# A hybrid decoder layer on eight cores: a value piece before the GLU's, later projections by column halves, rooms released in pairs, two output queues

**Profile.** One profiled execution on the slowest core, in us unless ns is written; L12 is line 12 of the kernel. 1 busy time (PEld: TensorE's weight loads), 2 busy tenths in 40 slices (PEclk: granted clock), 3 DMA queues, 4 the chain that ended last, 5 costly groups with the idle time before them and its releaser, 6 DMA issues.

```text
span 281.6 us, 4045 instructions; the slowest of 8 cores (278.0 to 281.6 us)
## 1 busy us (share of the span) xinstructions
PE 263.2 (93%) x1666; PEld 162.4 (58%) x1666; DVE 103.7 (37%) x158; ACT 77.4 (27%) x122; POOL 60.2 (21%) x57
## 2 busy tenths in 40 slices
PE   5399999999999999999999999999999999999970
PEld 1388445234798999734587639997674333333320
DVE  1794020012959798957546420223322001000001
ACT  2872201013643544231144500415201111000202
POOL 1000100000384899898500000000000000000001
PEclk9999999999999999999999999999999999999997
DMA  5999999999999995269996479837999999999951
GB/s 122 306 323 338 334 331 339 312 346 296 333 341 345 337 328 196 74 193 311 318 351 248 149 227 314 297 136 208 310 321 337 337 346 350 303 319 331 336 200 38
DMA packets 22385, 79.42 MB, mean 282 GB/s; under 512 B 2542, under 2 KB 2926, under 8 KB 22367
## 3 DMA queue, kind: packets, MB, share of 16 engines
q1 hardware_dynamic: 22203, 78.90, 85.5%
q10 hardware_dynamic: 164, 0.27, 0.3%
HBM read 78.90 MB, written 0.26 MB: 281 GB/s over the span
## 4 chain that ended last, share of the span: by engine, by line
PE 72%; DMA 9%; DVE 8%; POOL 4%; ACT 3%; issue 2%; SPq 1%; DVEq 0%; ACTq 0%
PE ps L1059 24%; PE ps L1022 13%; PE ps L1150 11%; DMA raw_extra<-weights 6%; PE ps L1081 5%; PE ps L1097 5%; POOL early L499 3%; DMA x_rows<-x_all 3%; PE ps L1102 3%; DVE probs L789 2%; PE ps L994 2%; DVE w_lo L740 2%; PE ps L1168 2%; PE ps L1192 1%; POOL y_rows L499 1%
## 5 line engine op out<-in xcount | busy, mean ns | idle before, releaser
L499 POOL TENSOR_TENSOR early<-u,prm 128x496 f32<-128x496 f32 x24 | 40.1, 1695 | 42.0 <-DVE u L844 34.5
L740 DVE TENSOR_TENSOR w_lo<-raw,w_hi 128x1024 fp32r<-128x1024 f32 x14 | 20.5, 1462 | 32.8 <-PE ps L1042 30.3
L1059 PE MATMUL ps<-raw,h_own 128*64 128x512 f32 x100 | 28.3, 594 | 0.0
L1150 PE MATMUL ps<-hn_hi,w_hi 128*128 128x264 f32 x128 | 26.9, 291 | 0.7 <-ACT k_sb L591 0.7
L1022 PE MATMUL ps<-w_hi,hn_hi 128*128 128x512 f32 x64 | 26.9, 420 | 0.4 <-DVE w_lo L740 0.4
L1150 PE MATMUL ps<-hn_hi,w_lo 128*128 128x264 f32 x128 | 26.1, 285 | 0.0
L1150 PE MATMUL ps<-hn_lo,w_hi 128*128 128x264 f32 x128 | 26.0, 285 | 0.0
L1022 PE MATMUL ps<-w_hi,hn_lo 128*128 128x512 f32 x64 | 25.7, 401 | 0.0
L537 ACT ACTIVATE w_hi<-raw 128x1024 fp32r<-128x1024 f32 x16 | 16.8, 1052 | 23.2 <-DMA raw<-weights 21.4
L1059 PE MATMUL ps<-raw,xs 128*64 128x512 f32 x96 | 21.9, 597 | 0.0
L1150 PEld LDWEIGHTS ps<-hn_hi,w_hi 128*128 128x128 f32 x128 | 20.0, 189 | 2.1 <-ACT k_sb L591 0.9
(11 more groups left out here) (183 smaller groups left out, 378.4 us busy)
## 6 DMA issues: line engine op xcount, KB each, us to landing
raw<-weights SPq DMA_DIRECT2D x120, 512.0 KB, 18.3
raw_extra<-weights SPq DMA_DIRECT2D x13, 512.0 KB, 14.1
x_rows<-x_all SPq DMA_DIRECT2D x4, 512.0 KB, 8.8
raw_hi<-weights SPq DMA_DIRECT2D x3, 512.0 KB, 16.9
raw_conv<-weights SPq DMA_DIRECT2D x2, 512.0 KB, 12.0
raw_own<-weights SPq DMA_DIRECT2D x2, 512.0 KB, 11.8
raw_third<-weights SPq DMA_DIRECT2D x2, 512.0 KB, 15.7
raw_q<-weights SPq DMA_DIRECT2D x1, 512.0 KB, 19.1
```

The costliest lines, as they stand in the source:

```text
L499: nc.gpsimd.tensor_tensor(products[PRODUCT_AT[i]], windows, taps, ALU.mult).then_inc(conv_mult, 1)
L740: V.tensor_tensor(lo_of(s), raw_of(s), hi_of(s).bitcast(F32), ALU.subtract).then_inc(split_lo, 1)
L1059: last = mm(ps[f * OWN:(f + 1) * OWN, bank, :], st[:, k, :], raw_of(s)[:, kk * CHUNK:(kk + 1) * CHUNK], start=start and n == 0 and kk == 0 ...
L1150: last = mm(k_ps[:, half], w, a[:, k, half], start=k == 0 and j == 0, stop=k == KT - 1 and j == 2)
```

**Old kernel.**

| | before |
|---|---|
| time, median of 2 runs | 283.64 us (283.46 to 283.83) |
| time of the profiled execution | 283.7 us |
| span of its slowest core, the profiled one | 281.6 us |
| spans of the 8 cores | 278.0 to 281.6 us |
| TensorE (PE) busy | 263.2 us, 93% |
| VectorE (DVE), ScalarE (ACT), GpSimd (POOL) busy | 103.7, 77.4, 60.2 us |
| weights and inputs read | 78.90 MB, mean 281 GB/s over the span |

**Task.**

```python
h_res = concat([meta, x])                       # 16 + 512 tokens, width 1024
hn = rms_norm(h_res, g1)
q, k, v = three projections of hn               # 16 heads of 64
fg = hn @ w_f + b_forget                        # one forget logit a head
glu_in = hn @ w_glu + b_glu                     # 2048 wide
gate_attn, gate_conv = sigmoid(hn @ w_ga), sigmoid(hn @ w_gc)
a = forgetting_attention(q, k, v, fg) @ w_attn_out
u = glu_in[..., :D] * sigmoid(glu_in[..., D:])
c = silu(layer_norm(causal_depthwise_conv(u, 31 taps)))
c = c @ w_conv_out + b_conv_out
h_res = h_res + (gate_attn * a + gate_conv * c) @ w_out
hn = rms_norm(h_res, g2)
h_res = h_res + square(relu(hn @ w_up)) @ w_down   # 1024 -> 4096 -> 1024
y = rms_norm(h_res, g3)[:, 16:]
```

**Change tried.**

- The fourth piece of the first value chunk moves ahead of the GLU's 16 pieces, in the order of loading and on TensorE; the splits and the copies of the values by ScalarE and VectorE move with it. Half of the forget gate's products now stand between the GLU's last product and the transposes of its results.
- The eight extra rooms are given to the pieces that follow the seventh key piece, one earlier than before, in pairs: TensorE signals `hn_used` inside the last keys' product, and the loads wait for that.
- AO, WO and now also the MLP's down product go by column halves in single steps, so that transposes and the start of the next unit stand between half steps. The down product has two banks in place of one.
- The last sum of squares is taken by ScalarE for one half and by VectorE for the other.
- The output's second half is written from ScalarE's DMA queue instead of SyncE's.

```diff
 _add(("v", 0), (0, 1))
 _add_unit(Q)
-_add(("v", 0), [2])
+_add(("v", 0), (2, 3))
 for _i in range(PER_CHUNK):
     for _c in range(GLU_CHUNKS):
         _add(("glu", _c), [_i])
-_add(("v", 0), [3])
 for _p in range(5):
     _add(("k", _p), [0])
 _add_unit(GA)
...
 MORE_SLOTS = [(PIECE_AT[("v", 1), 1], [CONV_SLOT]), (PIECE_AT[("v", 1), 2], [OWN_SLOT]),
-              (step_of(CO, 3), [THIRD_SLOT]), (PIECE_AT[("k", 6), 0], [HI_SLOT + splits_to("k", 5) % HI]),
-              (PIECE_AT[("k", 7), 0], [EXTRA_SLOT + _i for _i in range(EXTRA)] + [HI_SLOT + splits_to("k", 6) % HI]),
+              (step_of(CO, 3), [THIRD_SLOT]),
+              (PIECE_AT[("k", 6), 0], [HI_SLOT + splits_to("k", 5) % HI]
+               + [EXTRA_SLOT + _i for _pair in zip(range(EXTRA // 2), range(EXTRA // 2, EXTRA)) for _i in _pair]),
+              (PIECE_AT[("k", 7), 0], [HI_SLOT + splits_to("k", 6) % HI]),
               (step_of(AO, 0), [Q_SLOT]), (step_of(AO, 3), [PT_SLOT])]
...
-AO_BANKS, WO_BANKS, UP_BANKS, DOWN_BANK, SUM_BANK, GAIN_BANK, H_BANKS = (2, 3), (4, 7), (0, 2), 4, 6, 7, (1, 5)
+AO_BANKS, WO_BANKS, UP_BANKS, DOWN_BANKS, SUM_BANK, GAIN_BANK, H_BANKS = (2, 3), (4, 7), (0, 2), (4, 3), 6, 7, (1, 5)
...
                     sp.wait_ge(piece_used, FORMER_USE[s] + 1)
+                if EXTRA_SLOT <= SLOT[s] < EXTRA_SLOT + EXTRA and slot_uses(s) == 1:
+                    n = (SLOT[s] - EXTRA_SLOT) % (EXTRA // 2)
+                    if n < EXTRA // 2 - 1:
+                        sp.wait_ge(hn_used, n + 1)
+                    else:
+                        sp.wait_ge(piece_used, PIECE_AT[("k", PAIRS - 1), 0] + 1)
                 if SLOT[s] == CONV_SLOT:
...
-            for f in range(2):
-                rows = slice(f * OWN, (f + 1) * OWN)
-                sp.wait_ge(y_done[0], 1)
-                sp.wait_ge(y_done[1], 1)
-                sp.dma_start(out[:, f * CHUNK:(f + 1) * CHUNK], x_late[rows, :]).then_inc(out_done, 16)
+            sp.wait_ge(y_done[0], 1)
+            sp.wait_ge(y_done[1], 1)
+            sp.dma_start(out[:, 0:CHUNK], x_late[0:OWN, :]).then_inc(out_done, 16)
...
-            hi_until(splits_to("v", 0, 2))
+            hi_until(splits_to("v", 0, 3))
             copy_rows(Q, last_of(Q))
             high_q()
-            hi_until(splits_to("v", 0, 3))
+            keep_values(0)
+            hi_until(splits_to("k", 1))
             copy_rows("gates", LAST_GLU)
+            act.wait_ge(v_by_dve, 4)
             copy_rows("values", LAST_GLU)
-            hi_until(splits_to("k", 0))
             act.wait_ge(glu_biased, 2)
             A(ug[:, :, :], ug[:, :, :], ACT.Tanh, scale=0.5).then_inc(glu_gated, 1)
-            keep_values(0)
-            hi_until(splits_to("k", 1))
...
-            A(x_late[:, :], h_rows[:, :], ACT.Square, accum_out=t_r[:, 0:1]).then_inc(y_squared, 1)
+            A(x_late[:, 0:CHUNK // 2], h_rows[:, 0:CHUNK // 2], ACT.Square, accum_out=t_r[:, 0:1]).then_inc(y_squared, 1)
             act.wait_ge(y_summed, 1)
             act.wait_ge(y_std, 1)
             A(t_r[:, 3:4], ps[:, SUM_BANK, 0:1], ACT.Sqrt, bias=eps_rms, scale=1.0 / D).then_inc(y_std, 1)
             act.wait_ge(y_step, 1)
             act.wait_ge(y_gained, 1)
             A(x_late[:, 0:AT], scratch[:, 0:AT], ACT.Copy, scale=t_r[:, 2:3]).then_inc(y_done[0], 1)
+            act.wait_ge(y_done[0], 1)
+            act.wait_ge(y_done[1], 1)
+            nc.scalar.dma_start(out[:, CHUNK:], x_late[OWN:, :]).then_inc(out_done, 16)
...
-            lo_until(splits_to("v", 0, 2))
+            lo_until(splits_to("v", 0, 3))
             dve.wait_ge(wf_hi_s, 1)
             V.tensor_tensor(wf[:, :, F_LO:], wf_raw[:, :, :], wf[:, :, 0:H].bitcast(F32), ALU.subtract).then_inc(wf_lo_s, 1)
             dve.wait_ge(prm_in_s, 16)
             for rows in (slice(0, TAPS), slice(R_LG, R_CO + 1)):
                 V.tensor_scalar(prm[:, rows, :], prm[:, rows, :], 0.5, None, ALU.mult).then_inc(taps_halved, 1)
             dve.wait_ge(taps_halved, 2)
-            lo_until(splits_to("v", 0, 3))
+            keep_values(0)
+            lo_until(splits_to("k", 1))
 
             dve.wait_ge(piece_used, LAST_GLU + 1)
             V.tensor_copy(halo_rows, ps[:, HALO_BANK, :]).then_inc(halo_copied, 1)
-            lo_until(splits_to("k", 0))
             dve.wait_ge(small_turned, NTH_COPY["gates"] + 1)
             V.tensor_tensor(ug[:, :, HALO:], turned_own(TURN_BANK["gates"]), part(R_BGS), ALU.add).then_inc(glu_biased, 1)
             dve.wait_ge(halo_turned, 1)
@@ -843,8 +851,6 @@
             dve.wait_ge(cst_in, 16)
             V.tensor_tensor(u[:, :, 0:HALO], u[:, :, 0:HALO], valid.unsqueeze(1).broadcast_to([P, KT, HALO]),
                             ALU.mult).then_inc(u_ready, 1)
-            keep_values(0)
-            lo_until(splits_to("k", 1))
...
-            lo_until(splits_to("k", 2))
             dve.wait_ge(dec_hi_s, 1)
             dve.wait_ge(const_set, 4)
             V.tensor_tensor(dec[F_LO:F_LO + H, :], f_m, dec[0:H, :].bitcast(F32), ALU.subtract).then_inc(dec_lo_s, 1)
+            lo_until(splits_to("k", 2))
...
-            for j in range(2):
                 dve.wait_ge(h_turned, j + 1)
...
-            V.scalar_tensor_tensor(out=h_rows[:, :], in0=ps[:, DOWN_BANK, :], scalar=t_ss[:, 2:3], in1=h_rows[:, :],
-                                   op0=ALU.mult, op1=ALU.add).then_inc(y_ready, 1)
+            for j in range(2):
+                if j:
+                    dve.wait_ge(piece_used, last_of(("down", BLOCKS - 1)) + 1)
+                else:
+                    dve.wait_ge(down_half, 1)
+                cols = slice(j * CHUNK // 2, (j + 1) * CHUNK // 2)
+                V.scalar_tensor_tensor(out=h_rows[:, cols], in0=ps[:, DOWN_BANKS[j], 0:CHUNK // 2], scalar=t_ss[:, 2:3], in1=h_rows[:, cols],
+                                       op0=ALU.mult, op1=ALU.add).then_inc(y_ready, 1)
+            dve.wait_ge(y_ready, 2)
+            V.tensor_tensor_reduce(x_late[:, CHUNK // 2:], h_rows[:, CHUNK // 2:], h_rows[:, CHUNK // 2:], 1.0, 0.0, ALU.mult, ALU.add,
+                                   t_r[:, 1:2]).then_inc(late_squared, 1)
...
-            def forget_gate():
+            def forget_gate(first, end):
 
                 pe.wait_ge(wf_lo_s, 1)
                 pe.wait_ge(v_by_act, 1)
                 pe.wait_ge(v_by_dve, 1)
-                for k in range(KT):
+                for k in range(first, end):
                     for src in (hn_hi, hn_lo):
                         for h in range(2):
                             half = slice(h * HALF, (h + 1) * HALF)
                             last = mm(s_ps[0:F_LO + H, half], wf[:, k, :], src[:, k, half], start=k == 0 and src is hn_hi,
                                       stop=k == KT - 1 and src is hn_lo)
-                last.then_inc(f_done, 1)
+                if end == KT:
+                    last.then_inc(f_done, 1)
...
+            def half_step(unit, st, banks, n, j, half_done=None):
 
                 what, b = unit
-                for n in range(first, end):
-                    i = ROW_ORDER[what][n]
-                    pieces = [PIECE_AT[(what, 2 * b + f), i] for f in range(2)]
+                i = ROW_ORDER[what][n]
+                pieces = [PIECE_AT[(what, 2 * b + f), i] for f in range(2)]
+                if j == 0:
                     for s in pieces:
                         wait_landed(pe, s)
                     if unit == WO and n % 2 == 0:
                         pe.wait_ge(mixed, n // 2 + 1)
                     if unit == AO:
                         pe.wait_ge(att_s, 2 * i + 2)
-                    final = n == PER_CHUNK - 1
-                    for a, b_ in itertools.product(range(2), range(2)):
-                        j, kk = (a, b_) if final else (b_, a)
-                        k, cols = 2 * i + kk, slice(kk * CHUNK + j * CHUNK // 2, kk * CHUNK + (j + 1) * CHUNK // 2)
-                        for f, s in enumerate(pieces):
-                            last = mm(ps[f * OWN:(f + 1) * OWN, banks[j], 0:CHUNK // 2], st[:, k, :], raw_of(s)[:, cols],
-                                      start=n == 0 and kk == 0, stop=final and kk == 1)
-                            if j == 1 and kk == 1:
-                                last.then_inc(piece_used, 1)
-                        if final and j == 0 and kk == 1:
-                            last.then_inc(half_done, 1)
+                for kk in range(2):
+                    k, cols = 2 * i + kk, slice(kk * CHUNK + j * CHUNK // 2, kk * CHUNK + (j + 1) * CHUNK // 2)
+                    for f, s in enumerate(pieces):
+                        last = mm(ps[f * OWN:(f + 1) * OWN, banks[j], 0:CHUNK // 2], st[:, k, :], raw_of(s)[:, cols],
+                                  start=n == 0 and kk == 0, stop=n == PER_CHUNK - 1 and kk == 1)
+                        if j == 1 and kk == 1:
+                            last.then_inc(piece_used, 1)
+                if half_done is not None:
```

(114 more changed lines are left out.)

**Forecast.** TensorE, busy 263.2 of 281.6 us, was taken as the bound, so only waits could shrink: 0.4 + 0.6 + 0.5 + 1.5 + 0.6 = 3.6 us, less 0.4 for the convolution, net 3.2; forecast 280.4 us, range 278.7 to 282.6.

**After the run.** The edit hardly moved the run time (-0.28%).

The changed kernel took 283.46 us (median of 38 runs), the kernel before 283.72 us (37 runs). The ratio is 0.9972, without the few runs in which a whole die ran slower, and its 95% interval 0.9959 to 0.9986: faster by 0.3%, where 280.4 us and a range of 278.7 to 282.6 us had been forecast.

What follows compares the result with a forecast made beforehand.

Steps and rivals of the forecast that it cites:

- the charge of 0.4 us for the convolution's later start: At the probabilities' transposes: GpSimd starts about 5 us later, its 3.74 us idle swallows most, 0.4 us is lost.
- The strongest counter-case: GpSimd's 5 us delay passes through VectorE to TensorE's transposes, nothing gained at the weights: about 286.5 us; no separate chance given.
- The wait of 0.4 us before the forget gate: TensorE's wait before the forget gate goes, since the values are copied long before: 0.4 us saved.
- The half steps around the attention output and the output projection: Around WO, half steps partly fill TensorE's waits of 0.6 and 0.2 us: 0.6 of 0.8 us saved.
- The 1.5 us for late weights: TensorE's wait for late weights goes, as input rooms released in pairs close the third transfer hollow earlier: 1.5 us saved.
- The last square: TensorE's 1.7 us wait for the last square falls to 1.2 by early half eviction and split squares: 0.5 us saved.
- the output: At the end, the output's two issues, 1.16 us one after the other, go from two queues: about 0.6 us saved.
- the tail: The kernel's end: 0.5 us saved at the last square's wait plus about 0.6 us at the output's issues.
- All late terms: Savings after the gates: half steps 0.6, late weights 1.5, last square 0.5, output issues 0.6 us; together 3.2 us.

**Why the prediction was wrong.**

The forecast was 280.4 us, a net gain of 3.2 us; measured were 283.46 us, a ratio of 0.9972 to the kernel before.

**The step that failed: the charge of 0.4 us for the convolution's later start.** The change moves a value piece ahead of the GLU's, so GpSimd's products for the convolution start later. The reasoning was that GpSimd starts 5 us later, but idles 3.74 us soon after, so most of the delay is swallowed and only 0.4 us reaches TensorE, at the transposes of the probabilities. Half of that was right: GpSimd started at 79.9 instead of 74.6 us, and its second group of products 2.4 us later than before. But VectorE's scaling of the probabilities, which those transposes wait for, then started 1 to 2 us later relative to TensorE, and on seven cores of eight one of these scalings, beside GpSimd's products, took about 4.2 us instead of 1.2. Before, three cores had such a long one. Neither alone costs much: the kernel before and the kernel with the value piece put back have scalings of 4.3 us and waits of 0.6 us at most, and core 0 of the changed kernel had the delay with short scalings and no wait. Together they make TensorE wait 1.2 to 1.8 us on six cores and 2.4 us on the slowest, where the clock then fell to half and cost up to 1.7 us more. The step had charged 0.4 us; the slowest core paid about 4. That is the main cause of the measured outcome. It is shown from three sides: with the value piece put back and all else of the change kept the kernel took 280.1 us (ratio 0.9871); with the value piece moved and nothing else it took 285.33 us (1.0034); and with the whole change, but the scaling of the first four head pairs done by ScalarE, 279.96 us (0.9857), with no wait for the probabilities on any core.

**The metric's share.** In the profiled runs the cores' median span fell from 279.3 to 277.9 us. The sum was made on one core's trace and then called the time; but a long wait that is followed by half clock on any one of eight cores sets the slowest. In 28 of 33 runs with the change one core or more had a clock of 0.990 or lower, with a median time of 283.43 us; the other five had 281.23 us. In the eight runs of the two test kernels without the long wait no core was under 0.993, and of the 13 runs of the kernel before beside them one had a core under 0.990.

**The strongest counter-case** was the right path with the wrong size: the 5 us delay was to pass through VectorE whole, and nothing was to be gained at the weights, for 286.5 us. The delay passed through in part, by way of the long scaling and the clock, and the weights' wait went. The trace of before has a scaling of 4.35 us and one of 0.50 us of the same form, which the prediction does not mention: it was the sign that VectorE's step before TensorE's transposes had no fixed length.

**The gains, term by term.** The wait of 0.4 us before the forget gate went, as forecast. The half steps around the attention output and the output projection were to give 0.6 us of 0.8; from the sixth keys' product to the end of the last down they give 0.3 us (104.87 us before on a core without a wait for weights, 104.54 after). The waits are gone, but the profile's pages list the same 120 products there as busy for 15.5 us where they were 14.8; why is not shown. The down product by halves kept its pace: two steps that took 3.53 us take 3.55. The 1.5 us for late weights went on the slowest core, and so did 0.2 to 0.8 us on five others; the kernel with only the value piece moved kept 1.3 us of it, although its TensorE ran later. That the release in pairs did it fits the filled third hollow, but no run had that part alone.

The last square was sized too low, the output too high: from the last down to the first issue 3.45 us became 2.56, 0.9 us and not 0.5; from the issue to the end 3.3 us became 3.1 to 3.3, about 0.2 us and not 0.6. The second issue now begins with the first and not 0.65 us after it, but the end came only 0.2 us sooner; what takes the rest is not shown. Together the tail gave 1.0 to 1.1 us as forecast, which is luck, as two errors cancel.

All late terms were to give 3.2 us (0.6 + 1.5 + 0.5 + 0.6). On the slowest core before, the way from the sixth keys to the end took 113.6 us, and with the change it takes 110.2 to 110.4 on every core, about 3.3 us less. On the other cores, which had waited less for weights, the same stretch gave 1.3 to 2.7 us.

**What to carry to other kernels.**

When one engine's start is moved, follow the delay through every in-order engine that serves it, and look at the longest and not the mean duration of each step on that way. Here a VectorE step that scales a tensor while GpSimd multiplies took from about 1 to 4.35 us; on ScalarE it took 0.74 us each time, and the kernel 279.96 us. Where it cannot move, leave the matmuls enough slack for the long one. On a program of several cores a wait that hits one core by chance is worth its full length in the metric, and here up to 1.7 us of lost clock on top.

**What was unexpected in the hardware.**

- The same scaling of 128x528 values took 0.50 us once the convolution was over, and beside GpSimd mostly about 1.2 us, when it was let in after the running GpSimd product, and 4.2 us when it was let in only after GpSimd had stopped; some took 2.2 to 2.6 us. Which of these happens differs between cores that run the same program (1.25 us on core 0 and 4.18 us on core 3 in one run, both begun some 0.7 us into a product). What decides it stays open. With the value piece moved, 14 of the 16 cores of two profiled runs had a scaling of about 4 us, and without that 6 of 16. The subtraction of two 128x1024 tensors beside GpSimd took 2.59 us instead of 1.23.
- After idle stretches of the same 2.40 us one core kept full clock and another was granted half, at a price of 1.55 us. Over both kernels with the moved piece, four of six cores that had waited 2.4 us fell to half clock, and none of the eight that had waited 1.2 to 1.8 us.
- With a second queue for the output's second half the time from the first issue to the end fell by 0.2 us, not by the 0.6 us of the second issue.
